# Output products of the third and fourth mixer in three rounded passes, and layer normalisation rounded straight from the transposes, in a fused four-layer transformer kernel

### What does this kernel compute?

```python
for i in range(DEPTH):                      # second block, DEPTH = 2; b, s, d = 1, 256, 1024
    x = layer_norm(DN_ALPHA * x + 0.5 * swiglu(x, ffn1...), ln_g[i, 0], ln_b[i, 0])
    if i % 2 == 0:
        y = mixer_ab(x, ...)                # window attention | gated linear recurrence, then @ w_out
    else:
        y = mixer_c(x, ...)                 # gated delta rule over 8 heads of 128, then @ w_out
    x = layer_norm(DN_ALPHA * x + y, ln_g[i, 1], ln_b[i, 1])
    x = layer_norm(DN_ALPHA * x + 0.5 * swiglu(x, ffn2...), ln_g[i, 2], ln_b[i, 2])
    x = x + sigmoid(x @ ple_wg[i] + ple_bg[i]) * (p[i] @ ple_wp[i])

def layer_norm(x, g, b):
    mu, var = mean(x), mean(square(x - mu))
    return (x - mu) * rsqrt(var + LN_EPS) * g + b

def mixer_ab(...):
    ...
    return concatenate([ya, yb], axis=-1) @ w_out      # 256 x 1024 by 1024 x 1024

def mixer_c(x, w_in, ...):
    proj = x @ w_in                                    # 1024 -> 4096 + 16 logits
    ...
    b_logit, a_in = proj[..., 4096:4104], proj[..., 4104:4112]
    ...
    return o.reshape(b, s, 1024) @ w_out
```

### Which lines change?

1. The output products of the third and fourth mixer are made from split parts. The weights are laid out by rows of 256 input features (all 1024 outputs wide), ScalarE rounds each of the four chunks and VectorE makes its rest. VectorE writes the mixer's outputs as a rounded and a low part. For each chunk TensorE makes 24 products of 512 columns for each mixer chunk (four token/output tiles, two feature tiles, three terms). The fourth chunk's rounded weights reuse the place of the second chunk (third mixer) or the first (fourth mixer).
2. Layer normalisation: VectorE scales in quarters; the transposes follow the quarters; ScalarE writes `X_HI` with gain and shift directly from the transposes in PSUM; VectorE makes `X` after that and then `X_LO`. After `ffn2` and `ffn4` the transposes use other banks.
3. The first two chunks of a stage are multiplied in three sweeps over the features: `w_hi·x_hi`, `w_lo·x_hi`, `w_hi·x_lo`. The first sweep waits for the rounded parts alone. This helper is used at the entry of all six feed-forward stages, of both gating stages and of the fourth mixer, and of `ffn4` behind the gating stage; the third mixer has the like.
4. The fourth mixer's 16 logits come from one product with 64 output rows (two groups of 8, at rows 0 and 32) for each feature tile instead of two with 8, their weights loaded into the free half of `X`.

```diff
         def pe_chunks_as_features_come(pe, tag, chunks, banks):
+            tiles = [(i, j, bank) for i, bank in zip(chunks, banks) for j in range(2)]
+
+            def products(k, low_weights, x, first=False, last=False):
+                for i, j, bank in tiles:
+                    w = slice(k * 256 + j * P, k * 256 + (j + 1) * P)
+                    w = RING_R[:, (START[tag] + i) % SLOTS, w] if low_weights else w_hi_of(tag, i)[:, w]
+                    ins = pe.matmul(PS[:, bank, j * T:(j + 1) * T], w, x[:, k, :], start=(first and j == 0), stop=last, skip_group_check=True)
+                    if last and j == 1:
+                        ins.then_inc(multiplied, 1)
+
+            for i in chunks:
+                pe.wait_ge(split_hi, SPLIT_BASE[tag] + i + 1)
+            for k in range(DT):
+                if k % 2 == 0:
+                    pe.wait_ge(S["x_hi"], S.at("x_hi", (tag, k // 2)))
+                products(k, False, X_HI, first=(k == 0))
             for i in chunks:
                 pe.wait_ge(split_lo, SPLIT_BASE[tag] + i + 1)
             for k in range(DT):
+                products(k, True, X_HI)
+            for k in range(DT):
                 if k % 2 == 0:
                     pe.wait_ge(S["x_lo"], S.at("x_lo", (tag, k // 2)))
-                for i, bank in zip(chunks, banks):
-                    for j in range(2):
...
-                        pe.matmul(o, w_hi, X_HI[:, k, :], start=(k == 0 and j == 0), stop=False, skip_group_check=True)
-                        pe.matmul(o, w_hi, X_LO[:, k, :], start=False, stop=False, skip_group_check=True)
-                        ins = pe.matmul(o, w_lo, X_HI[:, k, :], start=False, stop=(k == DT - 1), skip_group_check=True)
...
+                products(k, False, X_LO, last=(k == DT - 1))
...
+        def pe_out_split_tokens(pe, tag, hi, lo, ready):
+
+            def products(i, t, h, terms, last=False):
+                for f in range(2):
+                    ws = slice(f * D + h * 512, f * D + (h + 1) * 512)
+                    w_hi, w_lo = w_hi_of(tag, i)[:, ws], RING_R[:, (START[tag] + i) % SLOTS, ws]
+                    k, ts = 2 * i + f, slice(t * P, (t + 1) * P)
+                    for x, w in {"hi": ((hi, w_hi), (hi, w_lo)), "lo": ((lo, w_hi),)}[terms]:
+                        ins = pe.matmul(PS[:, 2 * t + h, :], x[:, k, ts], w, start=False, stop=(last and f == 1), skip_group_check=True)
+                return ins
+
+            tiles = [(t, h) for t in range(2) for h in range(2)]
+            for i in range(4):
+                pe.wait_ge(split_lo, SPLIT_BASE[tag] + i + 1)
+                pe.wait_ge(S["mixer_output"], S.at("mixer_output", ready[i][0]))
+                if i < 3:
+                    for t, h in tiles:
+                        products(i, t, h, "hi")
+                pe.wait_ge(S["mixer_low"], S.at("mixer_low", ready[i][1]))
+                for t, h in tiles:
+                    if i == 3:
+                        products(i, t, h, "hi")
+                    ins = products(i, t, h, "lo", i == 3)
+                    if i == 3 and (t, h) != (1, 1):
+                        ins.then_inc(S["tokens_done"], S.mark("tokens_done", (tag, t, h)))
+                ins.then_inc(multiplied, 1)
...
-        def pe_layernorm(pe, tag, tok=TOK):
+        def pe_layernorm(pe, tag):
+            def turn(t, q):
+                if q < 2:
+                    pe.wait_ge(S["normed"], S.at("normed", (tag, t, q)))
+                else:
+                    pe.wait_ge(S["token_high"], S.at("token_high", (tag, t)))
+                for k in (2 * q, 2 * q + 1):
+                    ins = pe.transpose(ln_turned_at(tag, k)[:, t * P:(t + 1) * P], TOK[:, t, k * P:(k + 1) * P], IDENT)
+                if t:
+                    ins.then_inc(S["turned_back"], S.mark("turned_back", (tag, q)))
...
         def act_layernorm(act, order, tag, g, nxt):
...
+            if done in SPLIT_OUTS:
+                act_split_chunk(act, done, 3, free=START[done] + OUT_HI[done].index(OUT_HI[done][3]) + 1)
...
             for q in range(GROUPS):
-                act.wait_ge(S["ln_out"], S.at("ln_out", (tag, q)))
-                act.activation(X_HI[:, pair(q), :], XL[:, pair(q)], ACT.Identity).then_inc(S["x_hi"], S.mark("x_hi", (nxt, q)))
+                act.wait_ge(S["turned_back"], S.at("turned_back", (tag, q)))
+                for k in (2 * q, 2 * q + 1):
+                    ins = act.activation(X_HI[:, k, :], ln_turned_at(tag, k), ACT.Identity, scale=ln_gain(g)(k), bias=ln_shift(g)(k))
+                ins.then_inc(S["x_hi"], S.mark("x_hi", (nxt, q)))
...
         def dve_layernorm(dve, order, tag, g, nxt):
...
-            def scale(t):
+            def scale(t, q):
+                cs = slice(256 * q, 256 * q + 256)
+                dve.tensor_scalar(TOK[:, t, cs], PS[:, 2 * t, cs], MEANVAR[:, t, 0:1], RSTD[:, t:t + 1], ALU.subtract, ALU.mult).then_inc(S["normed"], S.mark("normed", (tag, t, q)))
...
+            if done in SPLIT_OUTS:
+                dve_split_chunk(dve, done, 3)
             dve_split_chunk(dve, nxt, 0)
...
             for q in range(GROUPS + 1):
                 if q < GROUPS:
-                    dve.wait_ge(S["turned_back"], S.at("turned_back", (tag, q)))
+                    dve.wait_ge(S["x_hi"], S.at("x_hi", (nxt, q)))
                     for k in (2 * q, 2 * q + 1):
-                        ins = dve.tensor_scalar(XL[:, k], turned_at(k), ln_gain(g)(k), ln_shift(g)(k), ALU.mult, ALU.add)
+                        ins = dve.tensor_scalar(XL[:, k], ln_turned_at(tag, k), ln_gain(g)(k), ln_shift(g)(k), ALU.mult, ALU.add)
...
 # third mixer, VectorE and ScalarE
+                    act_split_chunk(act, "mix2_out", 0, free=n0 + 5)
+                    act.wait_ge(S["biased"], S.at("biased", WH - 1))
+                    act_split_chunk(act, "mix2_out", 1, free=n0 + 5)
...
+            act_split_chunk(act, "mix2_out", 2, free=START["mix2_out"])
...
+            dve_split_chunk(dve, "mix2_out", 0)
...
+                dve.tensor_tensor(flat(CAT2_LO[:, hs, :]), PS[:, MIXED_BANKS[half], :], flat(CAT2_HI[:, hs, :]), ALU.subtract).then_inc(
+                    S["mixer_low"], S.mark("mixer_low", "attention" if half else "half attention"))
+            dve_split_chunk(dve, "mix2_out", 1)
...
-            dve.tensor_tensor(CAT2[:, 4:8, :], GR, BG, ALU.mult).then_inc(S["mixer_output"], S.mark("mixer_output", 2))
+            dve.tensor_tensor(CAT2_HI[:, 4:8, :], GR, BG, ALU.mult).then_inc(S["mixer_output"], S.mark("mixer_output", 2))
+            dve_split_chunk(dve, "mix2_out", 2)
+            dve.tensor_tensor(GR, GR, BG, ALU.mult).then_inc(order.sem, order.step())
...
+            dve.tensor_tensor(CAT2_LO[:, 4:8, :], GR, CAT2_HI[:, 4:8, :], ALU.subtract).then_inc(S["mixer_low"], S.mark("mixer_low", 2))
...
 # fourth mixer
-            for j in range(2):
-                for k in range(DT):
-                    ins = pe.matmul(PS[0:DH, 7, j * T:(j + 1) * T], sm("w_ba")[:, k * 16 + j * 8:k * 16 + (j + 1) * 8], X[:, k, LAT],
-                                    start=(k == 0), stop=(k == DT - 1))
+            pe.wait_ge(S["logit_weights_loaded"], S.at("logit_weights_loaded"))
+            for k in range(DT):
+                ins = pe.matmul(PS[0:64, 7, 0:T], logit_weights(k), X[:, k, LAT], start=(k == 0), stop=(k == DT - 1))
...
+            for i in range(2):
+                dve_split_chunk(dve, "mix3_out", i)
             for u in range(4):
...
-                ins = dve.tensor_tensor(o, o, ZS[:, 2 * u:2 * u + 2, :], ALU.mult)
...
+                dve.tensor_tensor(OD_HI[:, hs, :], o, ZS[:, hs, :], ALU.mult).then_inc(S["mixer_output"], S.mark("mixer_output", key))
+                dve.tensor_tensor(o, o, ZS[:, hs, :], ALU.mult).then_inc(order.sem, order.step())
...
+                dve.tensor_tensor(OD_LO[:, hs, :], o, OD_HI[:, hs, :], ALU.subtract).then_inc(S["mixer_low"], S.mark("mixer_low", ("heads", u)))
+            dve_split_chunk(dve, "mix3_out", 2)
```

More of the change, by code:

```diff
@@ L44 @@
 N_CHUNKS = N_USES - FF_CHUNKS
+SPLIT_OUTS = ('mix2_out', 'mix3_out')
 SMALL = {}
@@ L174, in build, with w_hi_of @@
         TURN_OF = {"ple2b": 2, "ple3b": 2, "ffn4": 1, "mix3_in": 1, "ffn1_lat": 2, "ffn2": 2, "mix2_in": 2}
-        w_hi_of = lambda tag, i: W0_HI[i % 3] if tag == "mix0_in" else W_HI[(i + TURN_OF.get(tag, 0)) % 3]
+        OUT_HI = {"mix2_out": (8192, 4608, 16384, 4608), "mix3_out": (12288, 14336, 16384, 12288)}
+        def w_hi_of(tag, i):
+            if tag in OUT_HI:
+                return arena(OUT_HI[tag][i], CHUNK_COLS, of=AR_R)
+            return W0_HI[i % 3] if tag == "mix0_in" else W_HI[(i + TURN_OF.get(tag, 0)) % 3]
         X_PARTS = arena(12288, DT, 2 * T, of=AR_R)
@@ new lines, in build @@
+        LN_BANKS = {"ffn2": (6, 7, 4, 5), "ffn4": (6, 7, 4, 5)}
+        ln_turned_at = lambda tag, k: PS[:, LN_BANKS.get(tag, TURN_BANKS)[k // 2], (k % 2) * T:(k % 2 + 1) * T]
+        def pe_layernorm(pe, tag):
[8 more added lines that the diff above has]
```

(85 more changed lines are left out.)

46 lines of the change are left out of this document (17 added, 29 removed).

### Where does the old version spend its time?

One profiled execution on the slowest core, in us unless ns is written; L12 is line 12 of the kernel. 1 busy time (PEld: TensorE's weight loads), 2 busy tenths in 40 slices (PEclk: granted clock), 3 DMA queues, 4 the chain that ended last, 5 costly groups with the idle time before them and its releaser, 6 DMA issues. The chain is left out here.

```text
span 2255.4 us, 32449 instructions
## 1 busy us (share of the span) xinstructions
PE 2168.2 (96%) x13626; PEld 1867.6 (83%) x13626; DVE 1362.3 (60%) x1566; ACT 957.6 (42%) x1078; POOL 164.9 (7%) x93
## 2 busy tenths in 40 slices
PE   6999999999999998999999999999999999889999
PEld 4887788888888856888888898888988897878888
DVE  4357845766665353666656675666666676636665
ACT  3312423545544333444444463444444465234443
POOL 0066500000000000000100101000100012001000
PEclk8999999999999999999999999999999998999999
DMA  8327914455455412455555433554455442124552
GB/s 330 112 94 308 410 48 146 176 186 186 165 189 186 159 38 75 152 193 195 188 192 195 152 131 142 194 195 169 175 195 189 149 169 94 40 75 161 190 195 80
DMA packets 52529, 373.10 MB, mean 165 GB/s; under 512 B 5776, under 2 KB 6800, under 8 KB 7888
## 3 DMA queue, kind: packets, MB, share of 16 engines
q1 hardware_dynamic: 51632, 367.78, 44.8%
q0 software_dynamic: 800, 3.93, 0.5%
HBM read 370.64 MB, written 1.05 MB: 165 GB/s over the span
## 5 line engine op out<-in xcount | busy, mean ns | idle before, releaser
L482 DVE TENSOR_TENSOR ring_r<-ring,AR_r 128x2048 fp32r<-128x2048 f32 x270 | 619.6, 2300 | 282.4 <-ACT AR_r L476 282.3
L476 ACT ACTIVATE AR_r<-ring 128x2048 fp32r<-128x2048 f32 x274 | 522.2, 1910 | 312.0 <-PE PS L379 195.0
L358 PE MATMUL PS<-AR_r 128*128 128x512 f32 x2240 | 533.2, 390 | 0.0
L358 PEld LDWEIGHTS PS<-AR_r 128*128 128x128 f32 x2240 | 415.5, 188 | 83.1
L362 PEld LDWEIGHTS PS<-AR_r,ring_r 128*128 128x128 f32 x2240 | 287.2, 191 | 10.9
L362 PE MATMUL PS<-AR_r,ring_r 128*128 128x256 f32 x2240 | 290.6, 283 | 0.0
L534 ACT ACTIVATE AR<-PS 128x512 f32<-128x512 f32 x140 | 83.7, 598 | 420.9 <-PE PS L362 420.9
L377 PE MATMUL PS<-AR_r 128*128 128x512 f32 x616 | 241.3, 392 | 0.0
L378 PE MATMUL PS<-ring_r,AR_r 128*128 128x512 f32 x616 | 241.2, 392 | 0.0
L379 PE MATMUL PS<-AR_r 128*128 128x512 f32 x616 | 240.2, 390 | 0.0
L379 PEld LDWEIGHTS PS<-AR_r 128*128 128x128 f32 x616 | 116.1, 188 | 24.8
(11 more groups left out here) (386 smaller groups left out, 3055.3 us busy)
## 6 DMA issues: line engine op xcount, KB each, us to landing
ring<-stream SPq DMA_DIRECT2D x346, 1024.0 KB, 4.8
X<-xt SPq DMA_DIRECT2D x1, 2048.0 KB, 9.4
AR<-bias POOLq DMA_DIRECT2D x1, 1536.0 KB, 7.0
AR<-pt POOLq DMA_DIRECT2D x2, 512.0 KB, 3.8
out<-X SPq DMA_DIRECT2D x4, 256.0 KB, 2.1
SM<-small SPq DMA_DIRECT2D x1, 545.0 KB, 4.3
AR<-invc SPq DMA_DIRECT2D x1, 512.0 KB, 15.3
X<-negl POOLq DMA_DIRECT2D x1, 512.0 KB, 6.2
```

What stands on the lines that cost most here:

```text
L358: pe.matmul(PS[:, (6, 4)[half] + j, :], block(w_hi_of(tag, i + half), j, k), X_PARTS[:, k, :], start=(k == 0), stop=False, skip_group_chec ...
L476: act.activation(w_hi_of(tag, i), ring[:, n % SLOTS, :], ACT.Identity).then_inc(split_hi, 1)
L482: dve.tensor_tensor(RING_R[:, n % SLOTS, :], ring[:, n % SLOTS, :], w_hi_of(tag, i), ALU.subtract).then_inc(split_lo, 1)
```

### How fast was the old version?

| | before |
|---|---|
| time, median of 3 runs | 2258.87 us (2254.57 to 2259.97) |
| profiled execution: its own time | 2257.27 us |
| profiled execution: span | 2255.4 us |
| mean granted TensorE clock | 0.987 |
| TensorE busy | 2168.2 us (96%) |
| VectorE busy | 1362.3 us (60%) |
| ScalarE busy | 957.6 us (42%) |
| DMA | 373.10 MB, mean 165 GB/s |

### Did it help?

New time over old: 0.9865, so faster.

| | before | after |
|---|---|---|
| time, median | 2258.87 us (5 runs, 2254.11 to 2260.59) | 2228.36 us (5 runs, 2223.89 to 2231.59) |
| profiled execution: its own time | 2257.27 us | 2223.89 us |
| profiled execution: span | 2255.4 us | 2222.0 us |
| mean granted TensorE clock in it | 0.987 | 0.990 |

The change makes the kernel 30.5 us faster; the ratio is 0.9865, with a 95% interval of 0.9848 to 0.9881. In a second set, on another occasion, it was 0.9875 (0.9855 to 0.9894).

A forecast was written before the change was run, and what follows sets the result against it. TensorE, busy for 96% of the span, was taken to set the time. Output products 12.0 + logits 3.5 + four normalisations 9 + gating and other entries 2 - added work 2 = 24.5 us less: 2234 us, range 2226 to 2245.

The forecast's parts named there:

- The output products: Third and fourth mixers: 96 products of 512 columns take 21.8 us instead of 27.8 each, 12.0 us less in all.
- The logits: Fourth mixer's logits: 16 recorded products instead of 32, halving 7.1 us, 3.5 us less.
- The four joins without gating: Four of six normalisations: shorter wait for scaling, start on the rounded part; 2.2 us gained at each, 9 us.
- The added work on VectorE: Eight splits of 2.3 us and the mixers' low parts, mostly hidden behind TensorE's first output chunks; 2 us charged.
- The gating joins and other entries: The two gating stages and the other stage entries: 2 us gained together.
- the rival case: Splits and low parts delay TensorE's output chunks, granted clock drops; gain eaten, 2264 us; slower had chance 0.02.
- The strongest way to the other side: Eight splits (18 us) and low parts stand wholly before TensorE's output chunks, clock drops: 2264 us; slower, chance 0.02.

### Why was the prediction right, and where its terms were off?

It forecast 2234 us, in a range of 2226 to 2245, and faster, by 24.5 us in its sum. The measured time is 2228.36 us, 30.5 us below the kernel before.

The main cause is twofold: shorter output products and shorter joins. The output products of the third and fourth mixer take 22.0 us for 27.8 each, 11.5 us in all; with them back in fp32 the kernel took 2243.7 us. The six joins, from the last product of a sub-layer to the first of the next stage, take 27.1 us in sum for 36.5, 9.4 us less; with the normalisation and the order of the first chunks both put back, the joins were at 36.5 us and the kernel at 2239.2 us. The logits give 3.4 us in the traces; no run put them back. With some 0.8 us in all at other entries and in the gating stages that is about 25 us from the traces. Over 34 executions of the kernel before and 10 of the kernel after the means are 28.8 us apart, and 25.4 us (standard error 0.6) of that is left once their granted clocks are set equal. That the first pair of medians is 30.5 us apart, and not 28.8, is scatter between executions.

- **The output products, forecast 12.0 us less: 11.5.** The forecast took the distance from start to start, 0.227 us, of the same form in a feed-forward stage, and not the duration of 0.39 us or a busy time. The measured stretch is 96 such steps. A full fp32 product of 256 columns shows as two records with 0.217 us of busy time each, 0.434 us together, where a rounded product of 256 columns starts every 0.12 us. For 512 columns that makes 0.87 us in fp32 and 0.68 us for three rounded products. The Trainium skill, "FP8 and Floating Point Precision", section "TensorE Precision Notes", has four passes through the array for true fp32. The factor between the two steps here is 3.6, which fits four passes: from 256 to 512 columns the step of a rounded product grows by 0.107 us (0.12 to 0.227), and four times that is 0.43. The three rounded products kept their step because the parts that VectorE and ScalarE make were there in time (idle before the group: 0.0).
- **The logits, forecast 3.5 us: 3.4.** Sixteen records for 32.
- **The four joins without gating, forecast 2.2 us each and 9 us in all: 2.3 and 2.3 us behind feed-forward stages, 1.4 and 1.9 us behind the third and fourth mixer, 7.8 us.** Without the 0.5 us of the next point it is 8.3 us. The joins behind the mixers were shorter before (5.84 us for 6.19), since only behind a feed-forward stage half a split (1.22 us) stood in front of gain and shift on VectorE; the forecast took one size for all four. After, three of these joins take 3.93 to 3.95 us.
- **The added work on VectorE, charged with 2 us: 0.5 us.** It is inside the 7.8 us above and shows in one place, behind the third mixer, where three splits (6.7 us) stand in front of the statistics: 4.40 us, and 3.93 us with the output products in fp32 and the splits gone.
- **The gating joins and other entries, forecast 2 us: 2.3 in all.** The two gating joins give 1.5 us. From the first gating stage's entry to that of `ffn4` it is 27.63 us for 28.25, but the first block of `ffn4` takes 0.2 us longer, and the end behind the second gating stage 0.1 us. From the last stage entry before `ffn1` to that of `ffn1` it is 345.5 us for 346.0. `ffn2` starts 0.9 us sooner, and its first block takes 0.9 us longer, so nothing of it is kept: an earlier start is worth only what the next wait leaves of it.
- **The errors partly cancelled.** Against the traces the products were put 0.5 us too high and the four joins 0.7, the charge for added work 1.5 us too high on the other side. That the sum of 24.5 us lies so near to 25 is in part luck.
- **What the forecast lacked: the granted clock.** It stood as a danger in the rival case alone, and worked the other way. TensorE's clock is at its full 2.4 GHz or at half of it; the sum had every term at the full clock. The kernel after has a mean granted clock of 0.9887, the kernel before 0.9863, and that is worth 3.4 us. Whether the change does it is not shown beyond this pooled difference: the executions come from more than one chip, and in the one set with both kernels the clocks are 0.9886 and 0.9868, with a standard error of 0.0012. By what means the change would raise it stays open. Longer waits of TensorE at the joins may bring it about: where they were longest (43.2 us in all six, the new normalisation with the old order) a stretch at half clock began in or behind all four joins without gating, and the mean clock was the lowest, 0.9845; at 32.0 us in sum it was three of four. But at 36.5 us it was one of four in each of three profiles, and at 27 to 28 us none, one and one, which hardly differs. The half clock can also lengthen a join that it falls into: in the kernel after, the one behind the fourth mixer took 4.80 us with it and 3.95 without. In the kernel before it cost nothing there: the join behind `ffn2` took 6.19 us with it and without, as TensorE's waits took it up. Behind 1280 us, two profiles of the kernel before lost 10.2 us each to the low clock, two of the kernel after 6.8 and 11.9. And in the first 367 us, which the change hardly touches, the loss goes from 7 to 19 us between executions. So there is a shift of the mean over all executions, and its place in the kernel isn't found. The Trainium skill, "TensorE: Matmul & The Clock Gate", section "What's actually happening", has the same two levels, and in these traces the granted clock at any moment is 0.5 or 1.0.
- **The strongest way to the other side, the added work on VectorE in front of TensorE with 2264 us:** it didn't come. No output product waited (idle before the group: 0.0), because TensorE took 5.5 us for each chunk and VectorE 2.3 us to split the next.

The forecast took the two parts of the change at the joins, the new normalisation and the new order of the first two chunks (three sweeps, the first on the rounded parts alone), together, and that hid how they depend on one another. The sweeps alone, with the old normalisation, shorten the six joins by 4.5 us (36.5 to 32.0, kernel 2238.1 us). The new normalisation alone, with the old order, lengthens them by 6.8 us (to 43.2) and gave a kernel of 2250.4 us, since it puts ScalarE's rounding before VectorE's gain and shift, and behind a feed-forward stage a whole split of 2.3 us before these, while the first product still waits for the subtraction. Both together shorten them by 9.4 us.

### What carries over to other kernels?

Where TensorE is busy for 96% of the time, price a changed product by the distance between starts of the same form elsewhere in the trace; three rounded passes save 5.8 of the 27.8 us in fp32 here, with the engines that make the parts staying ahead of it. At a join, move whatever the first product doesn't need behind it on each engine, and change the consumer's order together with the producer's: the consumer's alone gained 4.5 us at the joins, the producer's alone lost 6.8, both together gained 9.4. The granted clock is worth reading for every execution: it went from 0.983 to 0.989 between executions of the same kernel, which is 8 us at 1.4 us for each 0.001, and a difference of 0.0024 in its mean is worth 3.4 us.

### What did the runs show that had not been expected?

- The same kernel lost 27 us to the low clock in one execution and 38 us in another, with the same length to 0.01 us at each of the six joins. Its times over 34 executions went from 2252.3 to 2262.5 us.
- The half clock came at waits of a few us: at the join of `ffn4` and the fourth mixer in the kernel with the new normalisation and the old order, TensorE had waited 3.82 us and started its next products every 0.21 us, for 0.12 at the full clock, for some 6 us.
- An engine's longer work didn't cost anything where it was not in a chain: VectorE was busy 30 us more, ScalarE 22 us more.
